# The first pair of each ffn stage in another order, and two pairs in stage 0

## What was changed

In stage 0 the pairs begin at chunks 4 and 7 instead of 2, 5 and 8, and T3 of both is added by DMA. The loads of a stage's first pair are issued after the load of the next plain chunk instead of before it. The four sums of x are formed before the splits in chunk 0 instead of behind them; all their high parts are made on ScalarE in chunk 1, and their low parts on VectorE are spread through the pair, S2 first. In the chunk ahead of the first pair the second projection's operands of the chunk before it, and the gating of its second half, come before the sums T2 and T4. TensorE makes that second projection before the product T2 instead of after T1.

```diff
@@ -75,7 +75,7 @@
 
 
 
-PAIRED = {f: (2, 5, 8) for f in (0, 1, 2, 3, 4, 7)}
+PAIRED = {f: (2, 5, 8) if f else (4, 7) for f in (0, 1, 2, 3, 4, 7)}
 PAIRS = [(f, c) for f in range(8) for c in PAIRED.get(f, ())]
 
 
@@ -109,7 +109,7 @@
 
 
 OPN, PDN, USED = _count_operands()
-T3_BY_POOL = [p for p, (f, c) in enumerate(PAIRS) if c != PAIRED[f][0] or f in (2, 4)]
+T3_BY_POOL = [p for p, (f, c) in enumerate(PAIRS) if c != PAIRED[f][0] or f in (0, 2, 4)]
 PAIR_CHUNKS = {N0[S_FFN[f]] + c + i for f, c in PAIRS for i in range(2)}
 
 
@@ -466,34 +466,10 @@
                 out(m_of(f, c), g.raw_out[:], w_out[c])
 
             here = p < len(PAIRS) and PAIRS[p][0] == f and not (p and next_pair_early(p - 1))
-            if here:
-                if s:
-                    sp.wait_ge(g.x_new, 4 * X[s - 1] + 1)
-                block(p, 0)
-                block(p, 1)
             todo, all_units = 0, units(f)
             for at, (form, c) in enumerate(all_units):
                 before = all_units[at - 1][0] if at else None
-                after = all_units[at + 1][0] if at + 1 < len(all_units) else None
-                if form == "N":
-                    if before == "S":
-                        i += 1
-                        chunk(i)
-                        w_out_chunk(c - 1)
-                        todo = c
-                        continue
-                    if c == 0 and after == "S":
-                        w_out_chunk(0)
-                        todo = 1
-                    while todo < c:
-                        w_out_chunk(todo)
-                        todo += 1
-                    if c == 0 and here:
-                        block(p, 3)
-                        block(p, 2)
-                    i += 1
-                    chunk(i)
-                else:
+                if form == "S":
                     while todo < c:
                         w_out_chunk(todo)
                         todo += 1
@@ -503,6 +479,27 @@
                     w_out_chunk(c)
                     todo = c + 1
                     p += 1
+                    continue
+                i += 1
+                if before == "S":
+                    chunk(i)
+                    w_out_chunk(c - 1)
+                    todo = c
+                    continue
+                while todo < c:
+                    w_out_chunk(todo)
+                    todo += 1
+                chunk(i)
+                if here and f == 0 and c in (1, 2):
+                    for which in ((0, 1), (3, 2))[c - 1]:
+                        block(p, which)
+                elif c == 0 and 2 in PAIRED.get(f, ()):
+                    w_out_chunk(0)
+                    todo = 1
+                    if here:
+                        sp.wait_ge(g.x_new, 4 * X[s - 1] + 1)
+                        for which in (0, 1, 3, 2):
+                            block(p, which)
             while todo < NCH:
                 w_out_chunk(todo)
                 todo += 1
@@ -841,7 +838,7 @@
         last.then_inc(g.prod, 1)
 
     def summed(i):
-        pe.wait_ge(g.ss_lo, 4 * j + i + 1)
+        pe.wait_ge(g.ss_lo, 4 * j + (2, 1, 3, 4)[i])
         return g.sah[i], g.sal[i]
 
     pe.wait_ge(g.xt_lo, 16 * u + 16)
@@ -850,10 +847,13 @@
     pe.wait_ge(g.h, 22 * f + 2 * q + 2)
     product(y, x(1, 0), B21)
     turn(q)
+    if c == PAIRED[f][0]:
+        second(pending)
     product(a, summed(A_S2), T2)
     pe.wait_ge(g.st_cp, p + 1)
     product(z, summed(A_S1), T1)
-    second(pending)
+    if c != PAIRED[f][0]:
+        second(pending)
     pe.wait_ge(g.st_c, 7 * p + 1)
     product(y, summed(A_S3), T3)
     pe.wait_ge(g.st_c, 7 * p + 2)
@@ -1041,7 +1041,7 @@
 def act_x_sum(g, act, f, i):
 
     j = list(PAIRED).index(f)
-    act.wait_ge(g.sa_raw, 4 * j + i + 1)
+    act.wait_ge(g.sa_raw, 4 * j + 4)
     act.wait_ge(g.prod, PDN[N0[S_FFN[f]]])
     act.e.activation(g.sah[i], g.sa_raw_of(i).rearrange("p (k n) -> p k n", k=KT // 2), ACT.Copy).then_inc(g.ss_hi, 1)
 
@@ -1049,7 +1049,7 @@
 def dve_x_sum(g, dve, f, i):
 
     j = list(PAIRED).index(f)
-    dve.wait_ge(g.ss_hi, 4 * j + i + 1)
+    dve.wait_ge(g.ss_hi, 4 * j + (2, 1, 3, 4)[i])
     dve.e.tensor_tensor(g.sal[i], g.sa_raw_of(i).rearrange("p (k n) -> p k n", k=KT // 2), g.sah[i].bitcast(F32),
                         ALU.subtract).then_inc(g.ss_lo, 1)
 
@@ -1106,13 +1106,16 @@
     def pair(p, q, pending):
         c, n = PAIRS[p][1], N0[s] + PAIRS[p][1]
         act_block(g, act, p, T2)
-        turn(pending)
-        weights_out(pending)
-        act_block(g, act, p, T1)
+        if c != PAIRED[f][0]:
+            turn(pending)
+            weights_out(pending)
+            act_block(g, act, p, T1)
         act.wait_ge(g.prod, PDN[n] + 1)
         if p:
             act.wait_ge(g.silu, 22 * PAIRS[p - 1][0] + 2 * PAIRS[p - 1][1] + 4)
         act.e.activation(g.p1s, g.tr[1][:], ACT.Copy).then_inc(g.st_cp, 1)
+        if c == PAIRED[f][0]:
+            act_block(g, act, p, T1)
         act_block(g, act, p, T3)
         act.wait_ge(g.st_c, 7 * p + 1)
         act.wait_ge(g.rstd, 2 * R[s] + 1)
@@ -1152,18 +1155,23 @@
         elif after == "S":
             p = PAIRS.index((f, c + 1))
             act_block(g, act, p, B11)
-            if pending is not None:
+            if before == "S":
+                weights_out(c - 2)
+                act_block(g, act, p, B21)
+                read(0)
+                turn(c - 2)
+            elif c + 1 == PAIRED[f][0]:
+                weights_out(c - 1)
+                read(0)
+                act_block(g, act, p, B21)
+                turn(c - 1)
+                for i in (A_S2, A_S1, A_S3, A_S4):
+                    act_x_sum(g, act, f, i)
+            else:
                 turn(pending)
                 weights_out(pending)
-            elif before == "S":
-                weights_out(c - 2)
-            act_block(g, act, p, B21)
-            read(0)
-            if before == "S":
-                turn(c - 2)
-            if c == PAIRED[f][0] - 1:
-                for i in range(4):
-                    act_x_sum(g, act, f, i)
+                act_block(g, act, p, B21)
+                read(0)
             read(1)
             pending = c - 1
         elif pending is not None or before == "S":
@@ -1223,19 +1231,33 @@
     def pair(p, q, pending):
         c, n, first_one = PAIRS[p][1], N0[s] + PAIRS[p][1], PAIRS[p][1] == PAIRED[f][0]
         a, y, z = g.bank[0], g.bank[1], g.tr[1]
+        def gate0():
+            dve.wait_ge(g.prod, PDN[n] + 2)
+            dve.wait_ge(g.st_cp, p + 1)
+            dve.wait_ge(g.h, 22 * f + 2 * q + 2)
+            dve.e.tensor_tensor(g.silu0, y[:], g.p1s, ALU.add).then_inc(g.st_c, 1)
+
         dve_block(g, dve, p, T2)
-        dve_block_sum(g, dve, p, T1)
-        turn(pending)
-        weights_out(pending)
-        dve_block(g, dve, p, T1)
-        dve.wait_ge(g.prod, PDN[n] + 2)
-        dve.wait_ge(g.st_cp, p + 1)
-        dve.wait_ge(g.h, 22 * f + 2 * q + 2)
-        dve.e.tensor_tensor(g.silu0, y[:], g.p1s, ALU.add).then_inc(g.st_c, 1)
+        if first_one:
+            dve_x_sum(g, dve, f, A_S2)
+            dve_block_sum(g, dve, p, T4)
+            gate0()
+            dve_block_sum(g, dve, p, T1)
+            dve_x_sum(g, dve, f, A_S1)
+            dve_block(g, dve, p, T1)
+            dve_x_sum(g, dve, f, A_S3)
+        else:
+            dve_block_sum(g, dve, p, T1)
+            turn(pending)
+            weights_out(pending)
+            dve_block(g, dve, p, T1)
+            gate0()
         dve_block(g, dve, p, T3)
         dve.wait_ge(g.prod, PDN[n] + 3)
         dve.wait_ge(g.st_c, 7 * p + 1)
         dve.e.tensor_tensor(g.p1s, a[:], g.p1s, ALU.add).then_inc(g.st_c, 1)
+        if first_one:
+            dve_x_sum(g, dve, f, A_S4)
         dve_block(g, dve, p, B22)
         dve.wait_ge(g.prod, PDN[n] + 4)
         dve.wait_ge(g.st_c, 7 * p + 2)
@@ -1285,24 +1307,30 @@
         elif after == "S":
             p = PAIRS.index((f, c + 1))
             dve_block(g, dve, p, B11)
-            if pending is not None:
-                turn(pending)
-                weights_out(pending)
-            dve_block_sum(g, dve, p, T3)
-            dve_block_sum(g, dve, p, T2)
-            dve_block(g, dve, p, B21)
-            if before == "S":
-                weights_out(c - 2)
-                dve_block_sum(g, dve, p, T4)
-                turn(c - 2)
+            if c + 1 == PAIRED[f][0]:
+                weights_out(c - 1)
                 read(0)
+                dve_block(g, dve, p, B21)
+                turn(c - 1)
+                dve_block_sum(g, dve, p, T3)
+                read(1)
+                dve_block_sum(g, dve, p, T2)
             else:
-                read(0)
-                dve_block_sum(g, dve, p, T4)
-            if c == PAIRED[f][0] - 1:
-                for i in range(4):
-                    dve_x_sum(g, dve, f, i)
-            read(1)
+                if before != "S":
+                    turn(pending)
```

(19 more changed lines are left out.)

## The computation

```python
def rmsnorm(x, g):
    x32 = x.astype(jnp.float32)
    y = x32 * lax.rsqrt(jnp.mean(x32 * x32, axis=-1, keepdims=True) + EPS)
    return (y * g.astype(jnp.float32)).astype(x.dtype)

def swiglu(h, w_in, w_out):
    gate, up = jnp.split(h @ w_in, 2, axis=-1)
    return (jax.nn.silu(gate) * up) @ w_out
...
    for i in range(DEPTH):          # second block; the first has the same form with other mixers
        ...
        h = h + 0.5 * swiglu_ffn(rmsnorm_2(h, ffn1_norm[i]), ffn1_w_in[i], ffn1_w_out[i])
        ...                         # mixer
        h = h + 0.5 * swiglu_ffn(rmsnorm_2(h, ffn2_norm[i]), ffn2_w_in[i], ffn2_w_out[i])
```

## Where the time went without the edit

| what | before |
|---|---|
| median time, 3 runs | 2160.43 us |
| profiled execution, its own time | 2158.78 us |
| its span | 2157.5 us |
| TensorE busy | 2058.4 us (95%) |
| VectorE busy | 1544.1 us (72%) |
| ScalarE busy | 1145.0 us (53%) |
| mean granted TensorE clock | 0.986 |
| mean time of one 512-column multiplication (L561) | 391 ns |
| starts of successive multiplications, first chunk | 14.43, 14.66, 14.88 us |

### Its profile

One profiled execution on the slowest core, in us unless ns is written; L12 is line 12 of the kernel. 1 busy time (PEld: TensorE's weight loads), 2 busy tenths in 40 slices (PEclk: granted clock), 3 DMA queues, 4 the chain that ended last, 5 costly groups with the idle time before them and its releaser, 6 DMA issues. The chain is left out here.

```text
span 2157.5 us, 26237 instructions
## 1 busy us (share of the span) xinstructions
PE 2058.4 (95%) x10275; PEld 1713.5 (79%) x10275; DVE 1544.1 (72%) x1792; ACT 1145.0 (53%) x1419; POOL 89.5 (4%) x127
## 2 busy tenths in 40 slices
PE   6999999899999999989999999999999999998999
PEld 4787988688778788868877879888888788876787
DVE  6986596988798676688869866654455555767985
ACT  6554525555555467664555544453455444765553
POOL 1000000000000000000000000007000000000000
PEclk8999999999999999999999999999999999989999
DMA  7664426577466343557746643677637654215662
GB/s 239 195 214 145 152 84 214 188 232 224 137 195 207 130 155 98 189 202 224 234 147 195 195 156 131 203 224 214 178 121 178 209 196 159 74 45 176 195 215 79
DMA packets 229260, 374.68 MB, mean 174 GB/s; under 512 B 18654, under 2 KB 125578, under 8 KB 229136
## 3 DMA queue, kind: packets, MB, share of 16 engines
q1 hardware_dynamic: 218784, 351.56, 47.7%
q0 software_dynamic: 9408, 19.63, 5.4%
q10 hardware_dynamic: 944, 1.79, 0.3%
HBM read 371.38 MB, written 1.57 MB: 173 GB/s over the span
## 5 line engine op out<-in xcount | busy, mean ns | idle before, releaser
L585 DVE TENSOR_TENSOR w_lo_<-raw_in,w_hi_ 128x2048 fp32r<-128x2048 f32 (+1 forms) x261 | 409.5, 1579 | 158.5 <-ACT w_hi_ L575 158.3
L560 PE MATMUL bank<-w_hi_,xt_hi_ 128*128 128x512 f32 x1072 | 433.1, 404 | 10.5 <-DVE h_tok L1273 7.3
L562 PE MATMUL bank<-w_hi_,xt_lo_ 128*128 128x512 f32 x1072 | 419.9, 392 | 0.0
L561 PE MATMUL bank<-w_lo_,xt_hi_ 128*128 128x512 f32 x1072 | 418.9, 391 | 0.0
L575 ACT ACTIVATE w_hi_<-raw_in 128x2048 fp32r<-128x2048 f32 (+1 forms) x261 | 344.1, 1337 | 79.8 <-DMA raw_in<-ffn_w_in 32.7
L1003 DVE TENSOR_TENSOR w_lo_<-arena,w_hi_ 128x2048 fp32r<-128x2048 f32 x126 | 288.1, 2286 | 30.1 <-ACT w_hi_ L995 30.1
L1221 DVE TENSOR_TENSOR wo_lo_<-raw_out,wo_hi_ 128x2048 fp32r<-128x2048 f32 x80 | 183.4, 2293 | 165.6 <-ACT wo_hi_ L1104 165.4
L995 ACT ACTIVATE w_hi_<-arena 128x2048 fp32r<-128x2048 f32 x126 | 237.9, 1906 | 42.8 <-DVE arena L1029 41.4
L560 PEld LDWEIGHTS bank<-w_hi_,xt_hi_ 128*128 128x128 f32 x1072 | 202.4, 189 | 52.9 <-DVE h_tok L1273 8.7
L562 PEld LDWEIGHTS bank<-w_hi_,xt_lo_ 128*128 128x128 f32 x1072 | 201.9, 188 | 43.8
L561 PEld LDWEIGHTS bank<-w_lo_,xt_hi_ 128*128 128x128 f32 x1072 | 202.7, 189 | 37.3
(11 more groups left out here) (437 smaller groups left out, 3507.9 us busy)
## 6 DMA issues: line engine op xcount, KB each, us to landing
raw_in<-ffn_w_in SPq DMA_DIRECT2D x208, 512.0 KB, 5.6
raw_out<-ffn_w_out SPq DMA_DIRECT2D x88, 1024.0 KB, 4.9
arena<-ffn_w_in SPq DMA_DIRECT2D x72, 1024.0 KB, 6.0
raw_in<-hg_w_in SPq DMA_DIRECT2D x16, 1024.0 KB, 5.2
raw_in<-fox_w_in SPq DMA_DIRECT2D x16, 1024.0 KB, 5.4
arena<-ffn_w_in POOLq DMA_DIRECT2D x14, 1024.0 KB, 12.7
raw_in<-conv_w_in SPq DMA_DIRECT2D x12, 1024.0 KB, 5.1
raw_in<-hg_w_out SPq DMA_DIRECT2D x4, 1024.0 KB, 5.0
```

Source lines behind the costliest of these rows:

```text
L560: mm(o, xt_hi[:, k, tok], wh(k)[:, 0:w], start=first, stop=False)
L561: mm(o, xt_hi[:, k, tok], wl(k)[:, 0:w], start=False, stop=False)
L562: last = mm(o, xt_lo[:, k, tok], wh(k)[:, 0:w], start=False, stop=end)
L585: dve.e.tensor_tensor(g.piece(g.wl, n, half, k), raw, g.piece(g.wh, n, half, k).bitcast(F32), ALU.subtract).then_inc(g.w_lo, 4 if k is Non ...
```

## Measured

Run time went up by 0.82%.

The changed kernel took 2177.41 us (median of 4 runs, 2176.83 to 2183.32) against 2161.23 us before (4 runs): slower by 0.8%, ratio 1.0082 with a 95% interval of 1.0062 to 1.0102. Its profiled execution took 2176.91 us with a span of 2175.6 us. TensorE was busy for 2066.5 us (before 2058.4), VectorE for 1523.6 us (before 1544.1), at a mean granted TensorE clock of 0.984 (before 0.986).

The account below looks back on a forecast made before the run. TensorE was taken to bound the kernel, waiting for VectorE around each stage's first pair. Stage 0's 9 us plus 4 (stages 1, 3, 7) minus 3 (stages 2, 4) gave about 10 us: 2150 us, range 2135 to 2160.

Parts of the forecast that it names:

- Chunk 1 of stage 0 loads at once: Stage 0, second chunk: its wait for weights behind four blocks, 6.28 us, and about 3 us of slow clock go.
- The wait at B21 goes: First pairs: the second product's wait for the gating of the chunk before, 27.0 us in six first pairs, should go.
- T1 is ready hardly sooner: First pair: T1 hardly sooner; TensorE waits there some 4 us, and about 2 us before the last second product.
- 1 to 2 us back in each of stages 1, 3 and 7: Stages 1, 3 and 7: a gain of 1 to 2 us each from the new order around the first pair.
- VectorE's new waits for ScalarE: First pair: VectorE waits for ScalarE between sum and split of T2 and of T1, about 3 us.
- VectorE's sooner start: First pair: in the new order VectorE starts some 3 us sooner.
- In stages 2 and 4, where the DMA adds T3, the loss is 1 to 2 us: Stages 2 and 4: the DMA adds T3 and the old wait was shorter, so 1 to 2 us lost in each.
- Stage 0 gains about 9 us: Stage 0: net of chunk 1's early load, the first pair behind four plain chunks and the lost third pair, about 9 us.
- the pair fewer: Stage 0: the third pair is gone, 12 multiplications more at 0.23 us, costing 2.7 us.
- The 3 us that the first pair was to gain behind four plain chunks: Stage 0: first pair behind four plain chunks, with T3 off VectorE, gains some 3 us more.
- It would end slower, at about 2166 us: Whole kernel: if T1's new wait exceeds the old by 3 us and chunk 3 or stage 0's blocks land late; slower 0.10.
- every wait 2 to 3 us of slow multiplications behind it: TensorE after such a wait: multiplications at 0.63 us instead of 0.39 for a while, adding 2 to 3 us each time.

## Looking back

### Why the prediction was wrong

The forecast was 2150 us, faster by 10; the measured time was 2177.4 us, slower by 16. Term by term, between the two profiled executions: stage 0 was to gain about 9 us and lost 0.4; stages 1, 3 and 7 were to gain about 4 us together and lost 9.2; stages 2 and 4 were to lose about 3 us together and lost 10.2; stages 5 and 6, which the forecast left alone, took 1.7 us less.

The main cause of the loss is the order of VectorE's work. From the first pair of a stage up to the second product of the plain chunk behind it, VectorE sets the pace. The new order puts the split of a summed block directly, or nearly so, behind its sum, while ScalarE has to round the sum in between; VectorE's waits in front of the splits of the pairs' blocks grew from 30.1 to 55.6 us over the kernel. When the same operations were reordered on VectorE alone, so that other work filled those gaps, the kernel took 2160.6 us: a gain as large as the whole loss, with the loads, the two pairs of stage 0 and TensorE's order as in the changed kernel.

- *Chunk 1 of stage 0 loads at once, 6.28 us and 3 us of low clock go.* Right: TensorE turned h of chunk 0 at 32.2 us instead of 40.1 us.
- *The wait at B21 goes.* Right in five of six first pairs; 27.0 us became 5.0 us, all in stage 7, where ScalarE waited 3.5 and 4.1 us for two blocks to land.
- *T1 is ready hardly sooner; TensorE waits there some 4 us, and about 2 us before the last second product.* Right at T1, 3.4 to 4.6 us in the six first pairs; before the last second product it was 1.1 to 1.3 us in five of them, about half of what was forecast.
- *So 1 to 2 us back in each of stages 1, 3 and 7, and 1 to 2 us lost in 2 and 4.* This is the step that failed. The prediction had VectorE's new waits for ScalarE, at about 3 us (in stage 1 T2 and T1 cost 2.11 and 1.50 us), and it set them against VectorE's sooner start; but its sum stopped at the pair's last second product, where TensorE was indeed 2.5 us ahead in stage 1. VectorE was not ahead, it ended there 0.6 us later, and the next thing that TensorE needs from it is the low part of the turned h in the chunk behind the pair. In the old kernel the second product there already waited 0.65 us for it in stage 1; there was nothing to give. In the changed kernel it waited 2.9 to 3.7 us in each of the six stages, and in five the clock fell behind it, for 1.4 to 2.7 us more. Measured: +2.8, +0.2 and +6.2 us in stages 1, 3 and 7, and +5.0 and +5.2 us in 2 and 4. Stage 3 is the one in which the clock did not fall. With that low part moved ahead of one sum of 2.29 us, and nothing else, the kernel took 2158.8 us, although T1's waits stayed at 23.4 us.
- *In stages 2 and 4, where the DMA adds T3, the loss is 1 to 2 us.* Mis-sized for the same reason: counted from the last update of x, that low part of h came 3.4 us later in stage 2 (76.5 us against 73.1) and 3.7 us later in stage 4, and the low clock behind the wait made it 5.
- *Stage 0 gains about 9 us.* Its gain at chunk 1, about 8 us, came, and the pair fewer costs 2.7 us, as forecast. The 3 us that the first pair was to gain behind four plain chunks did not come: T1, the second products and the low clock behind them take 11.0 us (3.63 + 1.66 + 1.06 + 3.04 + 1.63) where the old first pair lost 8.3 us (5.32 + 1.97 + 1.03); and at the stage's end, where two plain chunks now follow the last pair, TensorE waits 3.33 us for the second-product weights, with 1.53 us of low clock. With three pairs there again the kernel took 2180.7 us, no better.
- *It would end slower, at about 2166 us, if T1's new wait exceeded the old wait at B21 by 3 us in the five other stages, and chunk 3 or the blocks of stage 0 came late.* It ended slower by another way: T1's wait was shorter than the old one in stages 1, 3 and 7 and 1.5 us longer in 2 and 4, and loading the blocks of stages 1, 3 and 7 ahead of chunk 1, with the first second-product weights, made the kernel slower still, 2192.9 us.

The clock is a part of the price. With twelve multiplications whose result is not used put into the wait of that second product, which then ran at full speed, the kernel took 2171.0 us: some 6 of the 16 us. The prediction gave every wait 2 to 3 us of slow multiplications behind it; in the old kernel it was 1.9 to 2.6 us at B21 in stages 0, 1, 3 and 7, but in stages 2 and 4, where B21 waited 2.1 us, the clock did not fall there. That the low clock at B21 cost the old kernel less than it costs here, because VectorE set the pace there, is likely but was not tested.

Once VectorE keeps up the kernel gains: with its gaps filled and the low part of h ahead of the sum T4, both at once, it took 2142.9 us, 0.8% under the kernel before. How much of this the change itself gives is open, since that place of the low part of h is new to the old kernel too and was not tried there.

### What to carry to other kernels

When a wait of the busiest engine is taken away, follow the engine that caused it to the next place where the two meet, and on until that engine is idle; a gain counts only from there, and a wait that is near zero there can grow by what was gained before it (here from 0.65 to 3.67 us in stage 1). An operation that needs another engine's pass over the result of the one just before it should not stand next to it in program order; here other work between the sum and the split was worth 17 us. A wait that is moved can cost more in its new place, when slow multiplications behind it fall on work that sets the end.

### What the runs showed of the hardware

Whether the clock fell behind a wait was not told by its length alone. In the changed kernel the second product behind the first pair waited 2.98 us in stage 3, and the multiplications after it kept their 0.23 us distance:

```profile
999.98 0.50 PE L903 MATMUL acc<-wo_hi_,ht_hi_ 128*128 128x512 f32 x1 [2.98 <-DVE ht_lo_ L1224]
1000.32 0.39 PE L904 MATMUL acc<-wo_lo_,ht_hi_ 128*128 128x512 f32 x1
```

In stage 7 it waited 2.94 us, the first two multiplications ran at full speed, and the stretch from 2055.7 to 2059.5 us shows a granted clock of 0.59:

```profile
2055.68 0.50 PE L903 MATMUL acc<-wo_hi_,ht_hi_ 128*128 128x512 f32 x1 [2.94 <-DVE ht_lo_ L1224]
2056.01 0.40 PE L904 MATMUL acc<-wo_lo_,ht_hi_ 128*128 128x512 f32 x1
2056.25 0.51 PE L905 MATMUL acc<-wo_hi_,ht_lo_ 128*128 128x512 f32 x1
2056.55 0.63 PE L903 MATMUL acc<-wo_hi_,ht_hi_ 128*128 128x512 f32 x1
```

At the lower level, 1.2 GHz, multiplications of 512 columns start 0.43 us apart (450.43 and 450.85 us in stage 1 of the changed kernel), at the upper 0.23 us. The Trainium skill (TensorE: Matmul & The Clock Gate, Part 1: The HAM clock gate) gives 426.7 and 215.7 ns for 512 columns; the lower level agrees with this trace, while at full clock this kernel needs some 0.01 us more. In the same section the Trainium skill says that the monitor runs free of the program, so that the point of the change moves from run to run. The waits fit that but do not prove it: in stage 2 the second product waited 2.93 us in the changed kernel and the clock fell, and 2.96 us with the blocks of stages 1, 3 and 7 loaded first, and it did not.
